# Order of turning, values and scores in the last attention of a two-block kernel

### What is the reference?

```
def second_block(x, p, ...):
    u = rmsnorm(h, g_mix)
    zq, zkv, zg, zc, zm = split(u @ w_in)
    kc, vc = compress(kv[0], ...), compress(kv[1], ...)
    o_c, o_s, o_w = nsa_attention(q, kc, vc, kv[2], kv[3], kv[4], kv[5])
    o = gates[0] * o_c + gates[1] * o_s + gates[2] * o_w
    y_a = o @ w_o_nsa
    ...
    h = h + (ga * y_a + gb * y_b) @ w_out

def query_block(...):            # 8 heads of 64, in 2 groups of 4; blocks of 128 queries
    o_c = masked_softmax(q @ kc.T, causal) @ vc
    o_s = masked_softmax(q @ ks.T, causal) @ vs
    o_w = masked_softmax(q @ kw.T, causal and dist < 512) @ vw
```

### Which lines change?

In each turn of TensorE's loop both groups are now turned one behind the other, then come the values of the unit before, and then all three score steps of the unit three ahead. Before, the first score step and the values stood between the two groups. The fetch of chunk GA1 waits for the values of unit 6, where it had waited for the last turning of unit 7.

```diff
                 if c == GA1:
-                    sp.wait_ge(s["pe_att"], val("pe_att", "pT", 7, 1, 2))
+                    sp.wait_ge(s["pe_val"], val("pe_val", 6))
                 load_chunk(c)
...
                 if un == 1:
                     compressed()
-                if un < 5:
-                    scores(un + 3, 0)
+                turned(un, 1)
                 if un:
                     values(un - 1)
                 if un == 4:
                     compressed_values(0)
-                turned(un, 1)
                 if un == 0:
                     second_layer()
                 if un == 3:
                     compressed_turned()
                 if un < 5:
-                    scores(un + 3, 1)
-                    scores(un + 3, 2)
+                    for n in range(3):
+                        scores(un + 3, n)
             values(7)
```

### What did one profiled run look like?

One profiled execution on the slowest core, in us unless ns is written; L12 is line 12 of the kernel. 1 busy time (PEld: TensorE's weight loads), 2 busy tenths in 40 slices (PEclk: granted clock), 3 DMA queues, 4 the chain that ended last, 5 costly groups with the idle time before them and its releaser, 6 DMA issues.

```text
span 2052.8 us, 23708 instructions
## 1 busy us (share of the span) xinstructions
PE 1988.6 (97%) x9876; PEld 1237.6 (60%) x9876; DVE 889.0 (43%) x1430; ACT 577.5 (28%) x901; POOL 59.4 (3%) x107
## 2 busy tenths in 40 slices
PE   8999999999999997989999889999999999999998
PEld 6888887443434342333434224776788888888886
DVE  4667663111111020111101012787997666667555
ACT  5434432100000000000000002448635344334445
POOL 1000010000000000000000000005200000000000
PEclk9999999999999999999999999999999999999999
DMA  9462257999999999999999997142222322322322
GB/s 355 165 245 84 98 204 294 369 424 419 430 418 431 430 430 428 430 432 430 430 421 431 431 430 327 64 124 42 81 84 83 118 88 82 121 85 82 113 83 82
DMA packets 115547, 529.58 MB, mean 258 GB/s; under 512 B 15493, under 2 KB 52465, under 8 KB 87921
## 3 DMA queue, kind: packets, MB, share of 16 engines
q1 hardware_dynamic: 115441, 528.07, 63.9%
HBM read 525.95 MB, written 2.10 MB: 257 GB/s over the span
## 4 chain that ended last, share of the span: by engine, by line
PE 95%; issue 2%; DMA 2%; DVE 1%; ACT 0%; SPq 0%; ACTq 0%; DVEq 0%
PE bank L1152 22%; PE bank L666 12%; PE bank L667 12%; PE bank L668 12%; PE bank L1238 11%; PE bank L1106 3%; PE bank L1123 3%; PE bank L687 3%; PE bank L673 3%; PE bank L675 3%; PE bank L677 3%; DMA f<-in_w_down_dram 1%; PE bank L1361 1%; PE bank L1471 1%; PE bank L1190 1%
## 5 line engine op out<-in xcount | busy, mean ns | idle before, releaser
L1152 PE MATMUL bank<-f,high 128*64 128x512 f32 x2048 | 462.6, 599 | 30.6 <-issue 28.8
L666 PE MATMUL bank<-r 128*128 128x512 f32 x912 | 359.4, 394 | 1.5 <-DVE r L2202 1.2
L668 PE MATMUL bank<-r 128*128 128x512 f32 x912 | 355.3, 390 | 0.0
L667 PE MATMUL bank<-r 128*128 128x512 f32 x912 | 355.2, 389 | 0.0
L1152 PEld LDWEIGHTS bank<-f,high 128*64 128x64 f32 x2048 | 147.3, 137 | 316.1 <-issue 311.9
L1238 PE MATMUL bank<-f,high 128*64 128x512 f32 x1024 | 231.8, 600 | 14.3 <-issue 12.6
L2552 DVE SCALAR_TENSOR_TENSOR f<-bank,low,f 128x512 f32<-128x512 f32 x64 | 48.0, 750 | 396.4 <-PE bank L1123 396.0
L1603 ACT ACTIVATE high<-bank 128x512 f32<-128x512 f32 (+2 forms) x97 | 54.4, 579 | 551.2 <-PE bank L687 408.5
L416 DVE TENSOR_TENSOR r<-f,r 128x1024 fp32r<-128x1024 f32 (+2 forms) x167 | 191.1, 1196 | 29.3 <-ACT r L410 29.2
L666 PEld LDWEIGHTS bank<-r 128*128 128x128 f32 x912 | 171.2, 188 | 43.3 <-issue 5.7
L668 PEld LDWEIGHTS bank<-r 128*128 128x128 f32 x912 | 171.2, 188 | 36.3
(11 more groups left out here) (420 smaller groups left out, 2030.1 us busy)
## 6 DMA issues: line engine op xcount, KB each, us to landing
f<-in_w_up_dram SPq DMA_DIRECT2D x58, 2048.0 KB, 17.0
f<-in_w_down_dram SPq DMA_DIRECT2D x56, 2048.0 KB, 20.2
f<-in_w_gate_dram SPq DMA_DIRECT2D x55, 2048.0 KB, 17.1
f<-in_w_up_dram SPq DMA_DIRECT2D x34, 1024.0 KB, 7.3
f<-in_w_in_dram SPq DMA_DIRECT2D x13, 2048.0 KB, 7.7
f<-in_w_down_dram SPq DMA_DIRECT2D x21, 1024.0 KB, 10.7
high<-in_w_ada_dram SPq DMA_DIRECT2D x32, 512.0 KB, 7.1
f<-in_w_gate_dram SPq DMA_DIRECT2D x16, 1024.0 KB, 10.5
```

Of the source, the lines that this page charges most:

```text
L666: pe.matmul(o, wh, xh, start=first, stop=False)
L667: pe.matmul(o, wl, xh, start=False, stop=False)
L668: return pe.matmul(o, wh, xl, start=False, stop=last)
L1152: ins = pe.matmul(o[64 * e:64 * e + 64, :], xsT[p % 2][:, 2 * k + r, 64 * e:64 * e + 64], ws[e](2048 * r + 512 * fc), start=k == 0 and r = ...
```

### What were the times without the change?

| | before |
|---|---|
| median of 3 runs | 2053.95 us |
| the profiled execution's own time | 2054.59 us |
| its span | 2052.8 us |
| PE busy | 1988.6 us (97%) |
| DVE busy | 889.0 us (43%) |
| ACT busy | 577.5 us (28%) |
| POOL busy | 59.4 us (3%) |
| granted TensorE clock, mean | 0.996 |

### What was predicted before the run?

The prediction took TensorE to bound the stretch from 1394 to 1466 us. New stalls of 3.3 us (units 0 to 2), 0.6 (unit 0), about 2 (unit 3) and about 3 (unit 4) sum to 9 us: 2062.5 us, range 2057 to 2067.5.

### Faster or slower?

Change in run time: +0.53%.

The changed kernel took 2064.53 us (median of 4, 2062.31 to 2065.84) against 2053.81 us in the same comparison: a ratio of 1.0053 (95% interval 1.0040 to 1.0065), 10.7 us slower. The profiled execution took 2062.31 us with a span of 2060.6 us. It lies 2.2 us under its median, and its earlier parts happened to run 2.8 us ahead of the trace before, so the two spans differ by less than the medians. The stretch itself is the cleaner measure. From the first turning of unit 0 to the last values it took 63.1 us before (1396.59 to 1459.68) and 73.6 us now (1393.83 to 1467.45): 10.5 us.

What follows compares the result with a forecast made beforehand.

Steps and rivals of the forecast that it cites:

- the change could win at most 1.9 us: Attention, 1394 to 1466 us: TensorE waits only 1.9 us in all and its work stays, so no more can be won.
- the last score step of each unit would wait for VectorE's late copy of the second group: Units 0, 1 and 2: last score step needs the bank of that copy; some 1.1 us stall each, 3.3 us.
- unit 3 would lose about 2 us at the banks of the compressed branch: Unit 3: compressed branch takes two more banks, TensorE waits for VectorE on both sides of it, about 2 us.
- unit 4 would lose about 3 us by two other operations of VectorE: Unit 4: a division (1.20 us) and a low part (0.68 us) stand ahead of the copy, about 3 us.
- The 0.6 us put on the late copies of the second layer's outputs: Unit 0: VectorE copies the second layer's outputs late, which holds the next turning for 0.6 us.
- The tail: End of the attention: late maxima of unit 7 keep it from winning back the loss; no size given.
- the late scaling that the forecast named: Unit 7: late maxima delay exponentials and scaling, keeping the tail from winning the loss back; no size given.
- the sum of 9 us: Attention: total of the predicted stalls in units 0 to 4, including the late second-layer copies, 9 us.
- The way to the other side: Middle of the attention: ScalarE, not TensorE, sets the pace and absorbs the stalls; kernel near 2055 us, no separate chance.
- the fetch would cost nothing: Fetch of chunk GA1: it starts at much the same place as before and costs nothing.

### Why the kernel became slower, and where the prediction held

The main cause: TensorE now waits for VectorE at the PSUM banks that the two share. TensorE's waits in the attention rose from 1.9 to 10.5 us, 7.4 of them at score steps that need the bank of turned weights which VectorE hasn't copied yet. VectorE is late as it was made to start late: its masks waited 2.1 us for score steps before and 16.6 us after. In the kernel before, the first score step and the values stood between the two turnings. The early score step gave VectorE its masks in good time, and the values, 2.3 us of work that needs no new bank, let it catch up. Both are needed. With all score steps late but the turnings apart the attention took 73.6 us, as with the whole change; with the values alone moved behind both turnings it took 74.6 us; with the first score step alone moved back ahead of the values, 76.1 us; in the kernel before 63.1 us. The parts don't add up, since each moves the wait for VectorE to another bank.

How much longer than the 63.1 us each one is comes from its waits and from a lower clock of TensorE behind them (one trace each; clock as the time that the granted clock lacked of full, waits in excess of the 1.9 us before):

| | attention | more than before | added waits | clock |
|---|---|---|---|---|
| the whole change | 73.6 | 10.5 | 8.6 | 1.7 |
| all score steps late, turnings apart | 73.6 | 10.5 | 6.8 | 3.4 |
| the values alone behind both turnings | 74.6 | 11.5 | 6.1 | 5.1 |
| the whole change, first score step ahead of the values | 76.1 | 13.0 | 7.9 | 5.1 |
| the whole change, VectorE's copies ahead of its masks | 69.0 | 5.9 | 5.6 | 0 |

So by waits alone the four slow orders lie 6.1 to 8.6 us over the kernel before, and their order among themselves is set by the clock as much as by the waits.

Point by point (the attention runs in eight units, 0 to 7, one for each turn of the loop in the diff; its third, compressed branch is worked in between and uses the same banks):

- That the change could win at most 1.9 us, as TensorE's work stays and it hardly waited, fits: nearly all the difference came as TensorE's waits and lower clock.
- That the last score step of each unit would wait for VectorE's late copy of the second group, about 1.1 us in each of units 0 to 2, held in mechanism and size, though the size was in part luck. The forecast took 1.2 us of masks and 0.56 us of copy, less 0.86 us of score work that covers them; that is 0.9 us and not 1.1. The 0.86 us is the length of a first score step, and the second, which stands there, covers less: first and second together took 1.57 us. The waits were 1.19 and 1.19 us in units 0 and 1 and 0.79 us in unit 2, where another 0.20 us stood at the first score step for the copy of the first group. These units grew by 1.1, 1.4 and 1.2 us.
- That unit 3 would lose about 2 us at the banks of the compressed branch held: it grew by 1.9 us. It has waits of 1.83 us for the copy and 0.92 us for the compressed weights, less 0.84 us of a wait that had stood there before.
- That unit 4 would lose about 3 us by two other operations of VectorE, a division and the low part of a split output, ahead of the copy had the right wait, but the unit grew by 3.8 us. Its waits were 2.17 us for the copy and 0.48 us for ScalarE, 2.65 us together, and its last score step took 0.95 us longer at the lower clock. The forecast had no term for the clock at all; 0.57 us more of it fell into the first turning of unit 5.
- The 0.6 us put on the late copies of the second layer's outputs was too much: the turning behind them took 0.3 us longer (1.58 against 1.31 us).
- The tail was given no term of its own, only that it would win nothing back. It did win nothing back, but only in small part by the late scaling that the forecast named. Units 5 to 7 grew by 1.1 us: 1.16 us of wait for a copy in unit 6, 0.61 us for GpSimd in unit 7 and 0.57 us of clock, less 1.07 us of a wait that had stood at the values of unit 4, make 1.3 us.
- So the sum of 9 us was 1.5 us short of the 10.5 us measured in the attention. The terms put too high (0.6 for 0.3 us, 3 for 2.65 us of waits) made up for part of the two that were left out, the clock (1.5 us) and the tail's waits (0.7 us). The measured 2064.5 us lies 2 us over the forecast of 2062.5 us and inside its range, 2057 to 2067.5.
- The way to the other side, that ScalarE paces the middle and swallows the stalls, did not come about. ScalarE itself waited for 16.3 us between 1394 and 1462 us, 14.0 of them for turned weights and values of TensorE (13.2 and 10.1 us before).
- That the fetch would cost nothing held: its transfers ran at a DMA share of 0.66 in the 4 us from 1464, with the last values ending at 1467.5, as with 0.61 in the 4 us from 1456 and an end at 1459.7 before, and no wait of TensorE for a DMA stands in the attention.

What the runs show beyond that: one copy in the wrong place of VectorE's order is not the whole fault. With VectorE's copy of the second group moved ahead of its masks in units 0 to 4, and TensorE's order as changed, the kernel took 2059.3 us: 4.6 us of the 10.5 came back in the attention, and 7.5 us of waits remained, at the masks and the compressed weights. With that done in unit 4 alone, unit 4 got 2.1 us shorter and the tail 1.3 us longer. The last maxima stand behind all of VectorE's earlier pieces, whatever their order, and they came 44.7 us after the start of the attention before, 54.0 us with the change, 49.8 us with the copies moved. So 9.3 of the 10.5 us had been lost by then. With the changed order in the last three units alone the kernel took 4.5 us more than before (1.1 to 2.9 parts in a thousand), of which the trace shows 2.9 us in the attention. The rest of that run's difference is not explained by its trace; the part ahead of the attention varies from one execution to the next (the attention began between 1393.8 and 1397.6 us in the eight traces).

### What carries over to other kernels?

Where two engines hand PSUM banks round a ring, work of TensorE that needs no bank of the ring is the cushion that lets the slower reader catch up: keep it between two uses of the same bank, and count for each `take` what the last reader has in its queue ahead of that bank. Give the reader its input as soon as that can be made, as its order is fixed: a late first input delays every release behind it. From about 1.8 us on, such a wait can cost more than itself: ten of the twelve that were so long here were followed by a spell at TensorE's lower clock, mostly 1.7 us lost each.

### What did the hardware show?

The clock. In the attentions of the eight traces no wait of TensorE up to 1.42 us was followed by less than full clock. Twelve waits were 1.83 us or longer, and behind ten of them it fell. Behind the one of 2.17 us it read 0.55 and 0.60 for two stretches of 2 us, and behind one of 1.90 us (with 0.42 us some 2 us before it) 0.60 and 0.55: about 4 us mostly at 1.2 GHz. Nine of the ten falls lacked 1.7 us of full clock each, and one, behind a wait of 1.90 us, 3.4 us. The length of the wait doesn't decide it. Waits of 1.83 and 1.84 us ahead of the same score step of unit 3 were followed by full clock in the changed kernel, by a fall to 0.61 (a stretch of 4 us) with the turnings apart and by one to 0.85 and 0.72 (two such stretches) with VectorE's copy moved in unit 4 alone; and the second longest wait of all, 3.02 us with the values alone moved, was followed by full clock. What decides it stays open. So a single trace of such a kernel can be off by 1.7 us or more either way. The runs don't show this in their spread: the changed kernel's four spread over 3.5 us and those of the kernel before over 1.2 us in the same comparison, but over 4.5 us in a later one with nine.

GpSimd beside VectorE. The first scaling of a group, 128x128, took 0.45 us at its shortest. It took 1.33 us in the changed kernel at 1442.25 us, while VectorE's division (L416, two SBUF inputs, 1.20 us) ran to 1443.26, and 1.89 us in unit 7 (groups of GpSimd in the changed kernel, from 1441.9 and from 1456 us; busy us, mean ns, idle before and its releaser):

```profile
L3116 POOL TENSOR_SCALAR high<-high,low 128x128 f32<-128x128 f32 x1 | 1.3, 1331 | 4.8 <-DVE low L2756 4.8
L3116 POOL TENSOR_SCALAR low<-low,high 128x128 f32<-128x128 f32 x1 | 1.9, 1889 | 0.0
```

The 0.32 us from the end of the division to the end of the scaling is within what that scaling needs by itself. The Trainium skill, "SBUF — State Buffer", section "SBUF: two separate sides", says that VectorE and GpSimd share a pair of ports, and that an operation of VectorE with two SBUF inputs, if it starts first, keeps a GpSimd operation that reads SBUF out until it ends. The trace agrees: the division began 0.19 us ahead of the scaling, which took 1.33 us in place of 0.45. Both kernels have this, 8.83 us for the eight scalings of unit 7 before and 8.82 after, so in unit 7 it is no cause of the difference.
